# Attention begun after Q1, with VG, RG1 and V1 jobs beside its units, in a hybrid attention and GLA step on eight cores

## The diff under test

The order of the panels becomes QG, G, RG0, V0, Q0, Q1, VG0, RG1, VG1, V1, and the attention begins after Q1. All 29 jobs of VG0, RG1, VG1 and V1 stand beside the units, two for each of the first 13 units and one for each of the next three; V1's go from the new tokens and the last block down to block 0, and the values of a pair of heads wait for the V blocks that they read. The gate decays, suffixes and GLA features stand beside the nine V0 jobs, and the features lie in the half of V that V1 fills later. GLA's output is made in one PSUM bank (7) in more and smaller steps, beside units 10 to 15. The projection is begun beside steps 17 to 20 of the attention: its GLA half for O0 to O2 and those attention pairs that are ready, in banks 0, 1 and 7; what is left for after the attention is the last pair for O0 to O2 and all of O3. The diff, cut:

```diff
-         "ada11", "Q0", "V1", "Q1", "RG1", "PK", "VG0", "VG1", "PV"]
-JOB_ORDER = ["QG", "G", "RG0", "V0", "Q0", "V1", "Q1", "RG1", "VG0", "VG1"]
+         "ada11", "Q0", "Q1", "VG0", "RG1", "PK", "VG1", "V1", "PV"]
+JOB_ORDER = ["QG", "G", "RG0", "V0", "Q0", "Q1", "VG0", "RG1", "VG1", "V1"]
...
-SLOT |= {"K0": 0, "K1": 1, "QG": 2, "G": 0, "V0": 1, "RG0": 2, "Q0": 0, "V1": 2, "Q1": 1, "RG1": 0, "PK": 0, "VG0": 2, "VG1": 1, "PV": 2}
+SLOT |= {"K0": 0, "K1": 1, "QG": 2, "G": 0, "V0": 1, "RG0": 2, "Q0": 0, "Q1": 2, "VG0": 1, "RG1": 0, "PK": 0, "VG1": 2, "V1": 1, "PV": 2}
 SLOT |= {n: i % NLATE for i, n in enumerate(LATE)}
-LATE_FREED_BY = ["PK"] * 2 + ["PV"] * 2 + ["VG1"] * 9
+LATE_FREED_BY = ["PK"] * 2 + ["PV"] * 2 + ["V1"] * 9
...
-        JOBS += [(n_, "N", t) for t in range(NBLK + 1)]
+        JOBS += [(n_, "N", t) for t in (range(NBLK + 1) if n_ != "V1" else range(NBLK, -1, -1))]
...
-TURNS = [("new", 0), ("new_turn", 0)] + [("turn", u) for u in range(U_EARLY + 2)] + [("out_turn", 0)] + [("turn", u) for u in range(U_EARLY + 2, NU)]
+TURNS = [("new", 0), ("turn", 0), ("new_turn", 0)] + [("turn", u) for u in range(1, NU)]
...
-SPLIT_AT = {2: "K1", 5: "QG", 9: "G", 15: "V0", 17: "RG0", 26: "Q0", 29: "V1", 37: "Q1", 39: "RG1"}
+SPLIT_AT = {2: "K1", 5: "QG", 9: "G", 15: "V0", 17: "RG0", 26: "Q0", 28: "Q1", 36: "VG0"}
...
-    gates = [("decay", i) for i in range(6)] + [("later", 0)] + [("suffix", i) for i in range(5)] + [("feat", i) for i in range(3)]
-    for j in range(JOBS_OF["RG1"][0]):
-        n = JOBS[j][0]
+    rg, v, q = JOBS_OF["RG0"][0], JOBS_OF["V0"][0], JOBS_OF["Q0"][0]
+    gates = {rg: ["alow 0"], rg + 1: ["decay 0"], v: ["decay 1"], v + 1: ["decay 2", "feat 0"], v + 2: ["decay 3"], v + 3: ["decay 4", "later 0"],
+             v + 4: ["decay 5", "feat 1"], v + 5: ["suffix 0"], v + 6: ["suffix 1", "feat 2"], v + 7: ["suffix 2"], v + 8: ["suffix 3", "suffix 4"],
+             q + 1: ["scores 0"]}
+    for j in range(JOBS_OF["VG0"][0]):
...
-        if j == JOBS_OF["RG0"][-1]:
-            steps.append(("alow", 0))
-        if n[0] == "V" and gates:
-            steps.append(gates.pop(0))
-    return steps + [("scores", 0)]
+        steps += [(g.split()[0], int(g.split()[1])) for g in gates.get(j, [])]
+    return steps
...
-GLA_AT = 15
-GLA_STEPS = {GLA_AT: ("gla_state",), GLA_AT + 1: ("gla_out", "gla_scale0"), GLA_AT + 2: ("gla_scale1",), GLA_AT + 3: ("gla_norm",)}
+FILL = list(range(JOBS_OF["VG0"][0], len(JOBS)))
+GLA_STEPS = {10: ["gla_state 0"], 11: ["gla_out 0", "gla_scale 0"], 12: ["gla_out 1", "gla_scale 1"], 13: ["gla_ds 0", "states 0", "mix_pairs 0"],
+             14: ["gla_norm 0", "gla_mix 0"], 15: ["gla_norm 1", "gla_mix 1"], 16: ["mix_pairs 1"]}
+SPLITS = {1: "RG1", 2: "VG1", 6: "V1"}
+PAGES = {5: "PK", 10: "PV"}
+
+O_STEPS = {17: [(0, 4, 8), (0, 0, 2)], 18: [(0, 2, 3), (1, 4, 8)], 19: [(1, 0, 3), (2, 4, 8)], 20: [(2, 0, 3)]}
+O_BANK = 0, 1, 7, 3
 
 
 def attention_script():
 
-    steps, v = [("begin", 0), ("split", "VG0")], 0
+    steps, v = [("begin", 0)], 0
     for s in range(NU + 3):
         if s < NU:
             steps += [("score", s), ("softplus", s)]
         if 0 <= s - 1 < NU:
             steps.append(("weigh", s - 1))
-        if s == 0:
-            steps += [("job", j) for j in JOBS_OF["RG1"]]
-        if s == 1:
+        if s == 6:
             steps.append(("silu", 0))
-        for _ in range(0 if s == 0 else 2 if s < 4 else 1):
-            if v < len(VG_JOBS):
-                steps.append(("job", VG_JOBS[v]))
-                if s == U_EARLY + 4:
-                    steps.append(("out_turn", 0))
-                if v > 0:
-                    steps.append(("state", v - 1))
+        for n in range(2 if s < 13 else 1):
+            if v < len(FILL):
+                steps.append(("job", FILL[v]))
+                if FILL[v] in VG_JOBS[1:]:
+                    steps.append(("state", VG_JOBS.index(FILL[v]) - 1))
                 v += 1
-        if s == 3:
-            steps.append(("split", "VG1"))
+        if s in SPLITS:
+            steps.append(("split", SPLITS[s]))
+        if s in PAGES:
+            steps.append(("pages", PAGES[s]))
+        steps += [("project", part) for part in O_STEPS.get(s, [])]
         if s >= 4 and s % 2 == 0:
             steps.append(("values", s - 4))
-        if s < 2:
-            steps.append((("new", "new_turn")[s], 0))
+        if s in (0, 3):
+            steps.append(("new_turn" if s else "new", 0))
         if 0 <= s - 2 < NU:
             steps.append(("turn", s - 2))
-        for name in GLA_STEPS.get(s, ()):
-            steps.append((name.rstrip("01"), int(name[-1] == "1")))
-        if s == GLA_AT + 4:
-            steps.append(("gla_mix", 0))
-    return steps + [("mix_attention", 0), ("states", 0)]
+        steps += [(g.split()[0], int(g.split()[1])) for g in GLA_STEPS.get(s, [])]
+    return steps + [("mix_pairs", 2)]
 
 
 def late_script():
-    steps = []
-    for n in LATE:
-        steps.append(({"O": "out", "U": "up", "D": "down"}[n[0]], int(n[1:])))
-        if n == "O3":
-            steps.append(("norm2", 0))
+    steps = [("project", (3, 4, 8)), ("out", 0), ("out", 1), ("out", 2), ("out", 3), ("norm2", 0)]
...
-    gl = Cursor(pre.at, ATT_SIZE - (pre.at - a_att))
     la, lacc = pre("log_decay", [P, NBLK, 256]), pre("later_log_decay", [P, 5, 256])
     sufe = pre("suffix_exp", [P, 2, 256])
-    bc, nx, ki = gl("gl_bc", [P, 2, NO]), gl("gl_nx", [P, 2, NO]), gl("gl_ki", [P, 2, NSUB, P])
-    kinv, qi = gl("gl_kinv", [P, 2, NEW]), gl("gl_qi", [P, 2, 2, P])
+
+    bc, nx, kinv = V[:, 4:6, 256:256 + NO], V[:, 6:8, 256:256 + NO], V[:, 4:6, 448:448 + NEW]
+    qi = at("gl_qi", [P, 2, 2, P], F32, a_att + 3 * CH * 4)
+    ki = lambda m, b0, b1: V[:, 2 * m + b0 // 2, 256 + b0 % 2 * P:256 + b0 % 2 * P + (b1 - b0) * P]
...
-                if n == "VG0":
-
-                    for j in (JOBS_OF["K1"][-2:] + JOBS_OF["V1"][-2:]):
+                if n == "O2":
+
+                    for j in (JOBS_OF["K1"][-2:] + JOBS_OF["V0"][-2:] + JOBS_OF["V1"][0:2]):
...
+                    for j in JOBS_OF[f"V{p // 2}"]:
+                        if JOBS[j][2] in range(4 * b, 4 * b + 4):
+                            evacuated(pe, j)
+                    if u in (U_EARLY + 1, NU - 4):
+                        pe.wait_ge(s_ma, 1 + (u == NU - 4))
...
-                order = (4, 5, 6, 7, 0, 1, 2, 3) if name[0] == "O" else range(KD)
-                for n, k in enumerate(order):
+                for k in range(KD):
                     if name == "U0":
                         pe.wait_ge(s_xg, 2 * min(k // 2, 2) + 3)
                         at_least(pe, s_xh, 2 * k - 10)
                         if k == 4:
-                            own_sums(2)
-                            own_sums(3).then_inc(s_ns, 1)
+                            for n in range(4):
+                                last = own_sums(n)
+                            last.then_inc(s_ns, 1)
                     if name == "U2":
                         pe.wait_ge(s_h2, k + 1)
                         pe.wait_ge(s_nn, 3)
-                    if name == "O0" and k == 0:
-
-                        pe.wait_ge(s_ma, 1)
-                        pe.wait_ge(s_mn, 2)
                     for m in range(2):
-                        last = pe.matmul(bank[2 * (q % 2) + m][:, 0:x.shape[-1]], w_[:, k, m * P:(m + 1) * P], x[:, k, :], start=(n == 0), stop=(n == KD - 1),
+                        last = pe.matmul(bank[2 * (q % 2) + m][:, 0:x.shape[-1]], w_[:, k, m * P:(m + 1) * P], x[:, k, :], start=(k == 0), stop=(k == KD - 1),
                                          skip_group_check=True)
                 last.then_inc(s_lj, 1)
+
+            def project(q, k0, k1):
+
+                w_ = loaded(f"O{q}")
+                pe.wait_ge(s_mg, 2)
+                pe.wait_ge(s_mn, 2)
+                if k0 < 4:
+                    pe.wait_ge(s_ma, k1 - 1 if k1 > 1 else 1)
+                if q == 3:
+                    pe.wait_ge(s_xx, NU)
+                for k in range(k0, k1):
+                    for m in range(2):
+                        last = pe.matmul(bank[O_BANK[q]][:, m * NO:(m + 1) * NO], w_[:, k, m * P:(m + 1) * P], mixT[:, k, :],
+                                         start=(k == 4 and m == 0), stop=(k == 3), skip_group_check=True)
+                return last
...
-                    pe.wait_ge(s_gD, 6)
+                    pe.wait_ge(s_gD, 5 if i < 2 else 6)
...
-                    evacuated(pe, VG_JOBS[-1])
-                    evacuated(pe, VG_JOBS[-2])
+                    for half_ in range(2):
+                        for j in JOBS_OF[f"VG{half_}"][-2:]:
+                            evacuated(pe, j)
                     pe.wait_ge(s_stc, 1)
                     pe.wait_ge(s_s0, 16)
-                    for b, r, p_, v_, tok, state in ((0, P, pt, vgo, slice(0, P), st), (1, NEW, pts, vgs, slice(P, NO), s0)):
-                        o_ = bank[b][0:r, :]
```

(143 more changed lines are left out.)

13 lines of the change are left out of this document (5 added, 8 removed).

## What the kernel has to compute

```python
mod = jax.nn.silu(c) @ w_ada + b_ada                       # w_ada 1024 x 6144
h = rms_norm(x, g_mix) * (1.0 + sc1) + sh1
q_sb, k_sb, v_sb, q_g, k_g, v_g, r_g, a_low = split_columns(h @ w_in)   # 512,512,512,256,256,512,512,16
# stick-breaking attention, 8 heads of 64, over the keys before each query (sample: 1024 cached ones too)
z = q @ k.T * 64 ** -0.5 + bias
log_stay = where(causal, log_sigmoid(-z), 0.0)
log_after = cumsum(log_stay, reverse=True) - log_stay
o_sb = where(causal, exp(log_sigmoid(z) + log_after), 0.0) @ v
# GLA, 4 heads, keys of 64, values of 128
log_a = log_sigmoid(a_low @ w_gla_gate + b_gla_gate) / 16.0
b = cumsum(log_a)                                          # within a chunk
q_dec, k_inv = q_g * 64 ** -0.5 * exp(b), k_g * exp(-b)
o_g = tril(q_dec @ k_inv.T) @ v_g + q_dec @ state          # state: decayed sum of k_g v_g of the chunks before
o_g = rms_norm(o_g, g_gla_out) * silu(r_g)
x = x + ga1 * (concatenate([o_sb, o_g]) @ w_out)
h2 = rms_norm(x, g_ffn) * (1.0 + sc2) + sh2
x = x + ga2 * (square(relu(h2 @ w_up)) @ w_down)           # w_up 1024 x 4096
y = rms_norm(x, g_final)
```

## Where the time went without the edit

| what | before |
|---|---|
| time, three runs | 499.53, 500.09, 556.92 us; median 500.09 us |
| the profiled execution's own time, its span | 499.39 us, 497.7 us |
| granted TensorE clock, mean of the profiled core | 0.947 |
| TensorE matmuls (PE) | 444.9 us, 89% |
| TensorE weight loads (PEld) | 390.6 us, 78% |
| VectorE (DVE), ScalarE (ACT), GpSimd (POOL) | 158.2 us, 159.0 us, 96.7 us |
| bytes | 86.64 MB, mean 174 GB/s |

### One profiled run, no edit

The page is one execution under the profiler, slowest core; times in us unless marked ns, Lnnn a source line. Parts: engine busy times, 40 slices in busy tenths (PEclk is TensorE's granted clock), DMA queues, the critical chain, the costliest instruction groups (busy, mean ns, idle before and its releaser), DMA issues.

```text
span 497.7 us, 7993 instructions; the slowest of 8 cores (492.0 to 497.7 us)
## 1 busy us (share of the span) xinstructions
PE 444.9 (89%) x3447; PEld 390.6 (78%) x3447; DVE 158.2 (32%) x312; ACT 159.0 (32%) x309; POOL 96.7 (19%) x85
## 2 busy tenths in 40 slices
PE   0654989999999999999699989898999999999995
PEld 0202687888886889998688867776899999999995
DVE  1301784000001124283644756565323111100004
ACT  3202684221302561331646645467014100000002
POOL 3320236321330330160733150000010000000000
PEclk9865889999999999999899999997699999999999
DMA  7999704399954001203430072229999988870001
GB/s 201 343 338 307 265 1 168 109 319 352 308 190 157 13 1 70 99 1 96 167 122 2 14 211 115 86 102 313 334 318 365 308 280 277 294 267 1 1 1 45
DMA packets 15653, 86.64 MB, mean 174 GB/s; under 512 B 2153, under 2 KB 6650, under 8 KB 7938
## 3 DMA queue, kind: packets, MB, share of 16 engines
q1 hardware_dynamic: 13456, 81.73, 48.7%
q0 software_dynamic: 1280, 4.20, 2.7%
q10 hardware_dynamic: 882, 0.21, 0.2%
HBM read 84.75 MB, written 1.38 MB: 173 GB/s over the span
## 4 chain that ended last, share of the span: by engine, by line
PE 76%; DMA 9%; DVE 7%; ACT 6%; issue 2%; SPq 1%; DVEq 0%; ACTq 0%
PE psum L835 15%; PE psum L998 12%; PE psum L681 10%; PE psum L682 9%; PE psum L683 9%; DMA ada_whole_g<-ada 7%; PE psum L866 3%; PE psum L784 2%; PE psum L762 2%; PE psum L842 2%; PE psum L687 2%; DMA w_raw<-win 1%; PE psum L736 1%; ACT hT L1062 1%; DVE pa_sums L1226 1%
## 5 line engine op out<-in xcount | busy, mean ns | idle before, releaser
L681 PE MATMUL psum<-w_hi,hT 128*128 128x256 f32 (+1 forms) x320 | 94.9, 296 | 5.5 <-DVE rT L1306 4.6
L682 PE MATMUL psum<-w_lo,hT 128*128 128x256 f32 (+1 forms) x320 | 91.5, 286 | 0.0
L683 PE MATMUL psum<-w_hi,hT 128*128 128x256 f32 (+1 forms) x320 | 91.4, 286 | 0.0
L471 POOL TENSOR_TENSOR w_lo<-w_raw,w_hi 128x1024 fp32r<-128x1024 f32 (+1 forms) x24 | 59.3, 2490 | 143.1 <-ACT w_hi L1072 143.1
L681 PEld LDWEIGHTS psum<-w_hi,hT 128*128 128x128 f32 x320 | 61.5, 192 | 12.7 <-issue 5.8
L682 PEld LDWEIGHTS psum<-w_lo,hT 128*128 128x128 f32 x320 | 61.7, 193 | 0.1
L683 PEld LDWEIGHTS psum<-w_hi,hT 128*128 128x128 f32 x320 | 61.5, 192 | 0.0
L998 PE MATMUL psum<-hidden,w_late 128*128 128x136 f32 x512 | 59.5, 279 | 0.0
L998 PEld LDWEIGHTS psum<-hidden,w_late 128*128 128x128 f32 x512 | 59.4, 190 | 0.0
L835 PE MATMUL psum<-h2T,w_late 128*128 128x136 f32 x448 | 52.1, 279 | 0.0
L835 PEld LDWEIGHTS psum<-h2T,w_late 128*128 128x128 f32 x448 | 52.0, 190 | 0.0
(11 more groups left out here) (265 smaller groups left out, 666.9 us busy)
## 6 DMA issues: line engine op xcount, KB each, us to landing
w_late<-wup SPq DMA_DIRECT2D x16, 1024.0 KB, 12.6
w_late<-wdown SPq DMA_DIRECT2D x16, 1024.0 KB, 5.7
ada_whole_g<-ada SPq DMA_DIRECT2D x6, 2048.0 KB, 12.7
w_raw<-win SPq DMA_DIRECT2D x11, 1024.0 KB, 8.7
ada_whole_v<-ada SPq DMA_DIRECT2D x3, 2048.0 KB, 11.2
xT_raw<-xT SPq DMA_DIRECT2D x3, 1376.0 KB, 39.7
w_whole<-ada SPq DMA_DIRECT2D x2, 2048.0 KB, 22.3
w_late<-wout SPq DMA_DIRECT2D x4, 1024.0 KB, 8.1
```

The source lines that it names most:

```text
L471: eng.tensor_tensor(lo[s][:, c], raw[s][:, c], hi[s][:, c], ALU.subtract).then_inc(s_lo, 1)
L681: pe.matmul(out, w_hi, x_hi, start=(k == 0), stop=False)
L682: pe.matmul(out, w_hi, x_lo, start=False, stop=False)
L683: return pe.matmul(out, w_lo, x_hi, start=False, stop=last)
```

## A guess before measuring

TensorE was taken to bound the kernel, losing only idle time and granted clock: about 20 us to be had less 5 us given back is 15 us, so 500 - 15 = 485 us, leaning to 484 us, range 476 to 494 us.

## On the chip

New time over old: 0.986, so faster.

The kernel after takes 492.10 us (median of 4 runs, 490.65 to 492.55), the kernel before 499.81 us beside it (median of 496.86, 499.53, 500.09 and 556.92); the ratio is 0.986 with a 95% interval of 0.9811 to 0.9909. That is 1.4% faster, clear of noise, and less than half of the 3.2% that was forecast.

What follows compares the result with a forecast made beforehand.

Steps and rivals of the forecast that it cites:

- TensorE's holes are what can be won: Whole change: no TensorE work goes, so the gain is only TensorE's idle holes and lost granted clock.
- About 20 us can be had, 11.7 us idle and 9.9 us of clock, less 5 us given back: From 224 to 360 us: 11.7 us idle and 9.9 us clock overlap in part; about 20 less 5 gives 15 us.
- The hole at the attention's start ends with VectorE's copy, queued behind the first unit: At 224 to 250 us, 5.05 us idle at clock 0.88: an RG1 job's copy stood behind the first unit's scans.
- Two jobs beside a unit cover ScalarE's and VectorE's part of it: Beside attention units: two jobs of about 3.05 us each, with scores and transposes, cover the helpers; copies needed two jobs later.
- The late holes come where units have one job or none, and are filled by V1's jobs, GLA work and projection: Late attention: 3.45 us idle at 300 to 340 us, 3.17 us at 340 to 360 us, clock 0.65 and 0.67; work fills them.
- Given back, 2 us in the V0 stage, 1 us at VG0's panel, 2 us at the tail: Costs: GLA preparation squeezed into nine V0 jobs, 2 us; later panel load, 1 us; little projection covering x1 and norm, 2 us.
- Transfers should not bind: Late weights still start after the job beside unit 15, so transfers should not bind; no cost was given.
- The strongest way to the other side, two new holes of 5 us with 3 us of clock each: At VG0's late load and split and the tail before the up projection: holes eat 16 us, time stays 500 us.

## Looking back

### Why the change brought half of what was predicted

The main cause of the measured outcome is this. The change takes 12.7 us off a core on which nothing else interferes (326.0 us to 313.3 us from the first job to the third up panel), by filling TensorE's holes. But the gathers of the cache pages stall ScalarE on the four cores of one die for 3 us and then 4 to 8 us; before, a single stall of 4 to 5 us cost 1.7 us, in the changed kernel the two cost 4.4 to 9.4 us, and the time is that of the slowest core. With the gathers exchanged for plain transfers on SyncE's queue (of the caches' first 1,024 rows in place of the page table's) the changed kernel took 484.04 us, where it had taken 492.10 us in another measurement. With plain transfers from GpSimd's own queue it took 485.46 to 485.94 us, 2.4% below the kernel before on the same chip, where the changed kernel with its gathers took 491.00 and 492.83 us.

- **That TensorE's holes are what can be won: right.** No matmul was removed, and on a core without the stall its idle time from the first job to the third up panel fell from 16.5 to 10.0 us, with the clock at full from the attention's start to its end.
- **About 20 us can be had, 11.7 us idle and 9.9 us of clock, less 5 us given back: too large for the typical core.** A core without the stall gained 12.7 us net: 6.5 us of idle time, and 6.2 us of busy time, which is put down to the clock (mean 0.96 before and 0.99 after on that way). With 15 us forecast, this step is too large by 2.3 us.
- **The hole at the attention's start ends with VectorE's copy, queued behind the first unit: right, and its root lay one step further back.** ScalarE stood at the load of VG0's panel ahead of the unit's softplus. Moving that one step in the kernel before cut the hole from 4.4 to 1.9 us.
- **Two jobs beside a unit cover ScalarE's and VectorE's part of it: nearly right.** TensorE waited three times, 1.8 us in all, for VectorE's copy of a VG job, which the prediction put at nothing.
- **The late holes come where units have one job or none, and are filled by V1's jobs, GLA work and projection: right of the projection, which pays most, and not of the GLA work.** The last job stands beside the same unit as before, and the GLA work was moved ahead, from units 15 to 19 to units 10 to 16. With the projection put back behind the attention, 7.15 us of idle time came back in 20 us, and the way up to the up projection grew by 10.4 us. Of the 12.7 us the projection brings 11.3 us, the reordered jobs 2.4 us, and 1.0 us is lost again in the first two up panels. Of the late holes before, 2.0 us were no lack of jobs but TensorE's wait for the copy of the sample's output, a step that the change moved elsewhere.
- **Given back, 2 us in the V0 stage, 1 us at VG0's panel, 2 us at the tail: too large by about half.** Measured are one new wait of 0.5 us ahead of the attention, 1.3 us at VG0's panel (two waits), and 1.0 us more for the first two up panels, in which TensorE is never idle.
- **Transfers should not bind: here the prediction failed.** The step asked whether the late weights come in time, which they do, and not what the transfers beside the units do to the engines; the sum put the gathers at nothing. The trace of before had the sign: on core 5 ScalarE was idle for 4.66 us with no releaser in the value gather, and TensorE waited on "issue" three times there, 1.7 us in all; the sum skipped the stretch of 275 to 300 us that holds them. In the changed kernel the stalls are two and up to 8.04 us long, and ScalarE copies out every other job, so one beside each unit, where it was one in two units before. On the slowest core TensorE was idle for 5.47 us from 250 to 310 us, against 0.66 us on a core without the stall, and the clock fell to 0.66 in the last ten. How much of the price comes of the longer stalls and how much of the lost slack was not tried apart.
- **The strongest way to the other side, two new holes of 5 us with 3 us of clock each: not at the places named.** VG0's panel cost 1.3 us and the tail 1.0 us. A loss of that kind did come, at the gathers, of 9.4 us on the slowest core against the 16 us feared.

What the stall is inside the chip stays open. ScalarE's wait has no releaser on its core, and in all five profiled runs that had stalls the last one of a gather ended 1.0 to 2.3 us after GpSimd's last issue of that gather; but GpSimd issued just as long on the die without a stall. The gather's packets do not fit as well: in the kernel before they went on for 6.6 us after ScalarE was back, on core 5. The Trainium skill, "Runtime: NRT & Kernel Launch", section "Instruction fetch mechanics", says that each engine's sequencer refills its instructions in 16 KiB blocks over a DMA queue of its own. The trace agrees on the size (q8, instruction: 27 packets, 0.44 MB). It does not bear out that a late block was the stall: while ScalarE stood in the key gather of the kernel after, no instruction block that the trace records was on the way on any of the four cores, and the next one began 1.1 to 1.6 us after ScalarE was back. Shown is that the indirect form brings the stall and the plain one does not. Why it falls on one die, and on the other one in the profiled run of before, was not tried either.

### What to carry to other kernels

When holes of the bounding engine are filled, the slack that hid short stalls of its helpers can go with them: look for idle time without a releaser in every stretch that gets denser, on the cores of both dies, and add it to the sum. Read the gain on a typical core and the time on the slowest one: here a core without the stall gained 12.7 us and the slowest span 7.2 us. Work that does not depend on the last units, such as half of the projection that follows, was worth 11.3 us beside them here, and the reordered jobs 2.4 us.

### What was not expected of the hardware

- Eight indirect transfers of 256 KB each, issued by GpSimd, stalled ScalarE for 2.95 to 4.10 us (keys) and 3.94 to 8.04 us (values) on four cores of one die, and not at all on the other die, in each of three measurements of the changed schedule, on at least two chips; the same bytes and packets by plain transfers of GpSimd stalled no core.
- The last such stall of a gather ended 1.0 to 2.3 us after GpSimd's last indirect issue. GpSimd took 9.8 us to issue eight indirect transfers and 4.25 us for eight plain ones of the same size.
- TensorE's clock fell from 1.00 to 0.66 over 300 to 310 us on the slowest core of the kernel after, behind 1.05 us idle in the 10 us before and 1.93 us idle in the stretch; on core 0, with a shorter stall at the same place, it did not fall.
- VectorE's scan of the first attention unit took 2.97 us in the kernel before, beside GpSimd's 4.70 us of subtracting the low parts, where later scans took 1.24 us:

```profile
240.93 2.97 DVE pa_sums L1226
...
309.26 1.24 DVE pa_sums L1226
```
